# Gate products of every second expert pair moved into the pair before

**Profile.** One profiled execution on the slowest core, in us unless ns is written; L12 is line 12 of the kernel. 1 busy time (PEld: TensorE's weight loads), 2 busy tenths in 40 slices (PEclk: granted clock), 3 DMA queues, 4 the chain that ended last, 5 costly groups with the idle time before them and its releaser, 6 DMA issues.

```text
span 1140.0 us, 14419 instructions
## 1 busy us (share of the span) xinstructions
PE 1090.0 (96%) x5534; PEld 637.2 (56%) x5534; DVE 569.8 (50%) x1083; ACT 329.8 (29%) x535; POOL 42.6 (4%) x77
## 2 busy tenths in 40 slices
PE   7999999999999999999999999999999999999992
PEld 5877656645443434335888855555787443434330
DVE  5677586646223323228675255648747323333225
ACT  5335256514111111114434324316523211111111
POOL 1300000000000000000000000111000000000000
PEclk9999999999999999999999999999999999999996
DMA  9434371956599999993324459997548699999961
GB/s 322 138 117 151 127 289 73 369 223 270 212 428 381 432 429 427 429 409 122 122 102 146 148 221 332 322 349 262 203 192 320 261 430 406 430 427 430 427 293 47
DMA packets 62890, 319.72 MB, mean 280 GB/s; under 512 B 5026, under 2 KB 5058, under 8 KB 50418
## 3 DMA queue, kind: packets, MB, share of 16 engines
q1 hardware_dynamic: 54386, 288.93, 63.9%
q0 software_dynamic: 8160, 28.80, 6.8%
q10 hardware_dynamic: 288, 1.23, 0.3%
HBM read 296.05 MB, written 22.89 MB: 280 GB/s over the span
## 4 chain that ended last, share of the span: by engine, by line
PE 86%; DVE 6%; DMA 5%; issue 1%; ACT 1%; SPq 0%; POOL 0%; DVEq 0%; ACTq 0%; POOLq 0%
PE bank L1178 30%; PE bank L1006 18%; PE bank L1035 9%; PE bank L966 4%; DMA ring<-in_w_exp_up 3%; PE bank L1499 3%; PE bank L1245 2%; PE bank L978 2%; PE bank L979 1%; PE bank L944 1%; PE bank L1489 1%; PE bank L1516 1%; PE bank L1314 1%; PE bank L1413 1%; PE bank L1399 1%
## 5 line engine op out<-in xcount | busy, mean ns | idle before, releaser
L1178 PE MATMUL bank<-ring_parts,XTt_parts 128*128 128x512 f32 x576 | 181.3, 396 | 0.3 <-DVE ring L2497 0.3
L1178 PE MATMUL bank<-ring_parts 128*128 128x512 f32 x576 | 180.7, 392 | 0.0
L1006 PE MATMUL bank<-ring,XTt 128*64 128x512 f32 x768 | 168.6, 593 | 2.3 <-DMA ring<-in_w_exp_up 2.3
L1178 PEld LDWEIGHTS bank<-ring_parts,XTt_parts 128*128 128x128 f32 x576 | 106.2, 188 | 30.1 <-issue 8.3
L1178 PEld LDWEIGHTS bank<-ring_parts 128*128 128x128 f32 x576 | 107.4, 188 | 24.1 <-issue 1.8
L1006 PEld LDWEIGHTS bank<-ring,XTt 128*64 128x64 f32 x768 | 55.4, 137 | 109.0 <-issue 107.3
L1035 PE MATMUL bank<-ring,arena 128*64 128x512 f32 x512 | 114.8, 601 | 0.6 <-DMA ring<-in_w_exp_down 0.6
L2047 DVE TENSOR_TENSOR arena<-XTt,bank 128x512 f32<-128x512 f32 x16 | 17.3, 1080 | 194.4 <-PE bank L1006 194.4
L707 DVE TENSOR_TENSOR ring_parts<-ring,ring_parts 128x4096 fp32r<-128x4096 f32 x21 | 92.7, 4420 | 22.8 <-ACT ring_parts L696 22.8
L696 ACT ACTIVATE ring_parts<-ring 128x4096 fp32r<-128x4096 f32 (+1 forms) x29 | 84.3, 2913 | 12.6 <-DMA ring<-in_w_in_ret 6.7
L1668 ACT ACTIVATE arena<-bank 128x512 f32<-128x512 f32 (+6 forms) x116 | 53.5, 489 | 89.1 <-PE bank L1178 49.8
(11 more groups left out here) (263 smaller groups left out, 1288.9 us busy)
## 6 DMA issues: line engine op xcount, KB each, us to landing
ring<-in_w_exp_down SPq DMA_DIRECT2D x32, 2048.0 KB, 13.8
ring<-in_w_exp_up SPq DMA_DIRECT2D x32, 2048.0 KB, 14.8
ring<-in_w_exp_gate SPq DMA_DIRECT2D x16, 2048.0 KB, 14.4
arena<-in_w_exp_gate SPq DMA_DIRECT2D x16, 2048.0 KB, 19.5
ring<-in_w_in_ret SPq DMA_DIRECT2D x12, 2048.0 KB, 9.4
ring<-in_state_ret SPq DMA_DIRECT2D x16, 1024.0 KB, 6.7
out_state_s<-ring POOLq DMA_DIRECT2D x16, 1024.0 KB, 6.1
ring<-in_w_in_attn SPq DMA_DIRECT2D x5, 2048.0 KB, 8.2
```

The costliest lines, as they stand in the source:

```text
L1006: last = pe.matmul(ps[64 * j:64 * j + 64, :], xs[:, k, x0:x0 + 64], w[:, k, :], start=(k == 0), stop=(k == KC - 1))
L1178: last = pe.matmul(ps[:, 0:width], x(t, a, k), w[c][:, k, 0:width], **at)
```

**Old kernel.**

| what | before |
|---|---|
| median of 3 runs (1141.17, 1317.33, 1144.89) | 1144.89 us |
| span of the profiled execution (its own time is not listed beside it) | 1140.0 us |
| TensorE matmuls, busy | 1090.0 us (96%) |
| weight loads of TensorE, busy | 637.2 us (56%) |
| VectorE busy | 569.8 us (50%) |
| ScalarE busy | 329.8 us (29%) |
| gate and up products (L1006), busy | 168.6 us + 56.3 us |
| down products (L1035), busy | 114.8 us |
| read from and written to HBM over the span | 280 GB/s |

**Computes.**

```python
def moe_tokens(xt, w_router, b_router, w_gate, w_up, w_down):
    ...
    gate = jnp.sum(jax.nn.one_hot(eidx, N_EXPERTS, dtype=F32) * gw[..., None], axis=1)
    h = jax.nn.silu(jnp.einsum('nd,edf->nef', xt, w_gate)) * jnp.einsum('nd,edf->nef', xt, w_up)
    return jnp.einsum('nef,efd->nd', h * gate[:, :, None].astype(h.dtype), w_down)
```

**Change tried.** The gate product of an odd pair no longer opens that pair. Its first four of eight steps stand behind the up product of the even pair before it, and the other four behind that pair's `gturn` and second part of the scatter, ahead of its down product. ScalarE's silu of it moves accordingly, behind the copy of the turned gates. The sync engine asks for the weights in a matching order.

```diff
--- before.py
+++ after.py
@@ -754,19 +754,35 @@
                     sp.wait_ge(sto_stored[c], RH * 16)
             for j in range(2):
                 sp.dma_start(extra[j].rearrange("p (k n) -> p k n", k=KC), expert_weights(L, 0, 2 + j)).then_inc(extra_landed[j], 16)
-            for p in range(1, 3):
+
+            def gates(p):
                 for j in range(2):
-                    expert_load(sp, L, j, p + 1, 1 - p % 2)
-                for j in range(2, 6):
+                    expert_load(sp, L, j, p, p % 2)
+
+            def ups(p):
+                for j in range(2, 4):
                     expert_load(sp, L, j, p)
-            for p in range(3, NPAIR - 1):
-                for j in (2, 3, 0, 4, 5, 1):
-                    if j < 2:
-                        expert_load(sp, L, j, p + 1, 1 - p % 2)
-                    else:
-                        expert_load(sp, L, j, p)
-            for j in range(2, 6):
-                expert_load(sp, L, j, NPAIR - 1)
+
+            def downs(p):
+                for j in range(4, 6):
+                    expert_load(sp, L, j, p)
+
+            gates(2)
+            ups(1)
+            gates(3)
+            downs(1)
+            ups(2)
+            downs(2)
+            ups(3)
+            gates(4)
+            downs(3)
+            for p in range(4, NPAIR):
+                ups(p)
+                if p % 2 == 0:
+                    gates(p + 1)
+                downs(p)
+                if p % 2 and p < NPAIR - 1:
+                    gates(p + 1)
 
         def overflow_loads(sp, L):
             S = over[L]
@@ -983,29 +999,42 @@
                 nemptied(lambda x: ("down", L, x - 1, 1), p)
                 scatter(p, lambda x: x - 1, range(3))
 
-            def pair(p, parity, half, group, first=False, final=False):
-                def columns_there(q):
-                    b, n = nth_group(lambda x, q=q: ("gather", L, x, q), group)
-                    pe.wait_ge(bank_free[b], n + 1)
-
-                if not parity and not first:
-                    for q in range(4):
-                        columns_there(q)
-                for what in range(2):
-                    ps = nfill(lambda x: (("gate", "up")[what], L, x), p)
+            def columns_there(q, group):
+                b, n = nth_group(lambda x, q=q: ("gather", L, x, q), group)
+                pe.wait_ge(bank_free[b], n + 1)
+
+            def first_products(what, p, parity, half, lines=range(KC), ahead=lambda k: None):
+
+                bk = USE[("gate", "up")[what], L, 0][0]
+                if lines[0] == 0:
+                    nfill(lambda x: (("gate", "up")[what], L, x), p)
                     for j in range(2):
                         wait_expert_landed(pe, L, 2 * what + j, p, parity, half)
-                    for k in range(KC):
-                        if first and what == 0 and k % 2 == 0:
-                            if 0 < k < KC - 2:
-                                gather(0, [k // 2 + 1])
-                            columns_there(k // 2)
-                        for j in range(2):
-                            w = extra[j].rearrange("p (k n) -> p k n", k=KC) if parity and what == 0 else expert_slot(2 * what + j)
-                            x0 = 128 * parity + 64 * j
-                            last = pe.matmul(ps[64 * j:64 * j + 64, :], xs[:, k, x0:x0 + 64], w[:, k, :],
-                                             start=(k == 0), stop=(k == KC - 1))
-                    last.then_inc(full((("gate", "up")[what], L, 0)), 1)
+                for k in lines:
+                    ahead(k)
+                    for j in range(2):
+                        w = extra[j].rearrange("p (k n) -> p k n", k=KC) if parity and what == 0 else expert_slot(2 * what + j)
+                        x0 = 128 * parity + 64 * j
+                        last = pe.matmul(bank[bk][64 * j:64 * j + 64, :], xs[:, k, x0:x0 + 64], w[:, k, :],
+                                         start=(k == 0), stop=(k == KC - 1))
+                if lines[-1] == KC - 1:
+                    last.then_inc(bank_full[bk], 1)
+
+            def gathered_ahead(k):
+                if k % 2 == 0:
+                    if 0 < k < KC - 2:
+                        gather(0, [k // 2 + 1])
+                    columns_there(k // 2, 0)
+
+            def pair(p, parity, half, group, following=None, first=False, final=False):
+                if not parity:
+                    if not first:
+                        for q in range(4):
+                            columns_there(q, group)
+                    first_products(0, p, 0, half, ahead=gathered_ahead if first else lambda k: None)
+                first_products(1, p, parity, half)
+                if not parity:
+                    first_products(0, *following, lines=range(KC // 2))
                 if parity and not final:
                     gather(group + 1)
                 elif not first:
@@ -1025,6 +1054,8 @@
                 last.then_inc(full(("gturn", L, 0)), 1)
                 if not first:
                     scatter(p, lambda x: x - 1, range(3, 6))
+                if not parity:
+                    first_products(0, *following, lines=range(KC // 2, KC))
                 nemptied(lambda x: ("hturn", L, x), p)
                 for j in range(2):
                     wait_expert_landed(pe, L, 4 + j, p, parity, half)
@@ -1042,10 +1073,10 @@
                 pe.matmul(bank[b][:, :], C["ident"], com[:, 0:512], start=True, stop=True)
             pe.wait_ge(x_rest, 4 * (L + 1))
             gather(0, range(2))
-            pair(0, 0, 0, 0, first=True)
+            pair(0, 0, 0, 0, following=(1, 1, 0), first=True)
             with pe.Fori(0, NPAIR // 2 - 1) as i:
                 pair(i * 2 + 1, 1, i, i)
-                pair(i * 2 + 2, 0, i + 1, i + 1)
+                pair(i * 2 + 2, 0, i + 1, i + 1, following=(i * 2 + 3, 1, i + 1))
             any_over = overflow_any(pe, L)
             pair(NPAIR - 1, 1, NPAIR // 2 - 1, NPAIR // 2 - 1, final=True)
             nemptied(lambda x: ("gturn", L, x), NPAIR - 1)
@@ -1615,12 +1646,16 @@
                     act.activation(xs[:, 2 * q:2 * q + 2, :], bank[b][:, :].rearrange("p (c s) -> p c s", c=2),
                                    ACT.Copy).then_inc(bank_free[b], 1)
 
-            def pair(p, gathered=None):
+            def gated(p):
                 ps, free = nth_full(lambda x: ("gate", L, x), p)
                 if not (isinstance(p, int) and p == 0):
                     b, n = nth(lambda x: ("up", L, x), p)
                     act.wait_ge(bank_free[b], n)
                 act.activation(sil, ps[:, :], ACT.Silu).then_inc(free, 1)
+
+            def pair(p, parity, following=None, gathered=None):
+                if not parity:
+                    gated(p)
                 if gathered is not None:
                     columns_in(gathered)
                 ps, free = nth_full(lambda x: ("hturn", L, x), p)
@@ -1632,17 +1667,19 @@
                 act.activation(GT[:, :], ps[:, 0:TOK], ACT.Copy, accum_out=gs).then_inc(free, 1)
                 b, n = nth(lambda x: ("gturn", L, x), p)
                 act.wait_ge(bank_free[b], n + 1)
+                if not parity:
+                    gated(following)
                 for h in range(2):
                     ps, free = nth_full(lambda x, h=h: ("down", L, x, h), p)
                     act.activation(single(ys[:, h * 512:(h + 1) * 512]), ps[:, :], ACT.Identity, scale=gs).then_inc(ys_high, 1)
 
             columns_in(0)
-            pair(0)
+            pair(0, 0, following=1)
             with act.Fori(0, NPAIR // 2 - 1) as i:
-                pair(i * 2 + 1, i + 1)
-                pair(i * 2 + 2)
+                pair(i * 2 + 1, 1, gathered=i + 1)
+                pair(i * 2 + 2, 0, following=i * 2 + 3)
             any_over = overflow_any(act, L)
-            pair(NPAIR - 1)
+            pair(NPAIR - 1, 1)
 
             S = over[L]
```

**Forecast.** The prediction took TensorE and the weight transfers as almost level, with gains limited by the transfers. Closed gaps less an emptier queue gave 1.5 to 2 us a layer, 3.5 us in all: 1141 us from 1144.9, range 1134 to 1149 us.

**Outcome.** Change in run time: +1.7%.

The kernel after takes 1162.47 us (median of four runs, 1160.14 to 1167.19). The kernel before, with a fourth run of 1144.67 us, takes 1144.78 us. The ratio of after to before, taken over the runs and not from the two medians, is 1.0172, with a 95% interval of 1.0147 to 1.0197: slower by 1.7%. The one run of 1317.33 us of the kernel before was disturbed and stands outside the ratio. The profiled execution took 1160.92 us with a span of 1159.2 us, 19.2 us above the span of before.

A forecast was written before the change was run, and what follows sets the result against it.

The forecast's parts named there:

- TensorE and the transfers run almost level: Expert stages: TensorE waits little (1.5, 1.1 and 3.6 us in the first), transfers run at 0.92, 0.96, then 1.00.
- a gain of TensorE is worth only what it lets the transfers gain: Expert stages: time saved on TensorE counts only as far as the weight transfers gain from it.
- The prediction's 235 us a layer at 428 GB/s: Expert weights: a layer's 48 transfers of 2 MB were claimed to take about 235 us at that rate.
- the wait of 1.1 us for the hidden product: First pair, first layer's expert stage: half a gate product, about 3.5 us, would cover this wait of TensorE.
- the 3.6 us for the turned hidden rows: First expert stage, five waits: would stay, as the gates' turn still follows the hidden rows' turn in the same bank.
- early gaps of 2.4 and 1.8 us: Transfers early in the stage: 0.08 of 30 us and 0.04 of 45 us idle, closable by odd gate buffers freed earlier.
- The second gap: Transfers in the 45 us after the stage's first 30 us: 0.04 idle, 1.8 us, expected to be closable.
- the last down weights are asked for up to 7 us later: Stage end: last gate product moves ahead of the previous pair's down product; queue may run empty about 2 us.
- The way to be slower that the prediction named: Expert stages: earlier-needed gate weights and late last down request add some 5 us of waits a layer, 1154 us; chance 0.02.

**Why the prediction was wrong.**

The prediction was 1141 us, a small gain, with a range of 1134 to 1149 us; measured were 1162.47 us, 1.7% slower. The main cause of the outcome is that TensorE waits for expert weights: 9.9 and 10.3 us in the two expert stages, against 1.9 and 0.9 us before. With half of every weight transfer left out, the changed kernel has no such wait and takes 1134.78 us. So the products in their new order are not slower; the weights for them come later.

They come later for two reasons, both set by when a buffer is free and where its request stands. The program counts pairs from 0, so its odd pairs are the second, fourth, sixth and eighth.

- **The new order of requests, the larger part.** The sync engine asks for weights in program order, and a request that waits for its buffer holds up those behind it. The change put both gate pieces of the seventh pair behind the down weights of the sixth; one of the two used to stand ahead of them. Around 430 us that left only the up weights to ask for in 18.8 us, and the transfers fell to a share of 0.55. At the start of a layer the fourth pair's gate weights stood ahead of the second pair's down weights, which came 5.0 us late. With the requests in one order for all pairs (up, next gate, down, with the early ones sorted by need) and the products as the change has them, the ratio to the kernel before falls from 1.0172 to 1.0069. The Trainium skill, page "DMA: Bandwidth & Descriptors", section "Anatomy of one DMA — SWDGE (gpsimd) path", states that DMA engines don't wait on semaphores, and that such a wait happens on the issuing sequencer ahead of dispatch. The trace agrees for the sync engine's queue: gate requests whose buffers were free at about 413 us left at 440.06 us, right behind the down requests of 439.21 us.
- **The shorter stretch for the down weights of odd pairs.** Down weights have one set of buffers. It comes free when one down product ends and is read when the next begins. The moved gate product, 6.9 us, used to lie in that stretch; without it 22.4 us became 15.5 us, while two pieces with nothing ahead of them took 12.9 us to land. With the one order of requests for all pairs, all waits for weights of the first stage stand at the down products of odd pairs (7.4 us). With the second half of the gate product put behind the down product as well, the stretch is 19.0 us (429.84 to 448.88 without the wait), and the ratio falls to 1.0029 (0.4% less, with intervals that just meet). These waits are 2.6 us there, read from an execution 5.8 us faster than that run's median. The 0.3% that then remains was not taken apart.

Now the prediction step by step.

- **That TensorE and the transfers run almost level: right. That a gain of TensorE is worth only what it lets the transfers gain was drawn too sharply.** The prediction's 235 us a layer at 428 GB/s counts all 48 transfers; 40 of them are asked for within a stage, which at that rate is 196 us of the 205.4 us that the first stage took before. With half transfers the same stage took 200.4 us. So the two are within a few us of each other, and neither has much to spare. The Trainium skill, page "DMA: Bandwidth & Descriptors", section "Where 436 GB/s comes from", puts the ceiling of a core's SBUF ports at 435.2 GB/s. The trace agrees: in stretches of 25 us and more at full share (0.99 to 1.01), the rows of both kernels stand at 417 to 431 GB/s.
- **That the wait of 1.1 us for the hidden product is covered and the 3.6 us for the turned hidden rows stay: right.** The first is gone from the trace, the other is 3.6 us in five waits as before. The first down product, which had run slowly after the first wait, is faster as well (8.51 us before, 7.04 us after).
- **That the buffers of the odd gates come free earlier, so that early gaps of 2.4 and 1.8 us close and carry the gain: wrong.** This is the step that failed first. The 2.4 us, read from a share of 0.92 between 300 and 330 us, was not a gap that buffers could close. It lies ahead of the first request of the stage, at 301.88 us, and from 310 to 360 us the transfers of the kernel before were full (their rows stand below). The second gap grew. The requests for the odd gates did move up (315.11 us against 327.40 us), but ahead of the second pair's down weights, which are needed sooner; the down product waited 5.0 us, and what its end sets free was asked for later. The share between 330 and 375 us fell from 0.96 to 0.88, from 1.8 to 5.4 us of idle transfers. The prediction gave the new order of requests no cost and no reason for that.

```profile
301.88 0.81 SPq L744 DMA_DIRECT2D ring<-in_w_exp_gate  x2
```

```profile
300.00:310.00 10.00, 8.87 (x44) 2.85 (x40) 1.03 (x1) 0.78 (x2) 0.00 (x0) 1.00 0.74 282
310.00:320.00 10.00, 9.22 (x39) 3.29 (x40) 1.69 (x5) 1.81 (x4) 0.00 (x0) 0.83 1.00 429
```

- **That the last down weights are asked for up to 7 us later, with about 2 us of empty queue: right for the last pair, and left out for the others.** In the first stage they were asked for 27.5 us before its end and are now asked for 20.2 us before it, and the last down product waits 0.6 us (1.4 us in the second stage). The same shortening holds for the fourth and the sixth pair. I looked at the end of the stage, where the chain of waits ends, and not at the stretch from free buffer to first read in the middle.
- **The way to be slower that the prediction named pointed the right way, with a mechanism that holds in small part.** It had gate weights needed earlier and a late request of the last down weights, with 5 us more of waits a layer and 1154 us, a time that its own range left out. Measured were 8.0 and 9.4 us more. Gate weights and the last down weights make only 1.7 and 2.5 us of the waits; the rest is for the second pair's down weights (5.0 and 3.8 us) and for up weights (3.2 and 4.1 us). Its price also lacked the clock: after the wait of 5.0 us a down product took 8.78 us, and so did an up product after a wait of 2.7 us, where others take 7.0 to 7.1 us.

For the first stage the sum closes: 8.0 us more of waits for weights, 3.5 us for two products at the lower clock (twice 8.78 − 7.04), less 1.1 us for the wait that went and 1.5 us for the first down product, makes 8.9 us; the stage is 9.2 us longer.

**What to carry to other kernels.**

In a stage whose transfers are nearly full, moving a product changes two things besides its own waits: when its buffer comes free, and how long other buffers have between being freed and being read. Write down both times for each buffer, in every pair of the period, and compare the shortest stretch with the measured landing time of its transfer; here the down buffers had 15.5 us, and 12.9 us of landing left 2.6 us for anything queued ahead. Then list the requests of one queue by when they may leave and when they are needed: one that waits long must not stand ahead of one that is ready, and one that is ready must not stand ahead of one that is needed much sooner.

**What the runs showed of the hardware.**

A wait for weights often cost more than its own length. The granted clock of TensorE, after the wait of 5.0 us (kernel after, 340 to 350 us):

```profile
340.00:350.00 10.00, 7.41 (x28) 2.52 (x30) 0.75 (x1) 0.69 (x1) 0.00 (x0) 0.83 1.00 424
```

A mean of 0.83 means that for part of these 10 us the lower of the two levels (1.2 GHz) was granted. It is a loss of 1.7 us, which is what the product took longer (8.78 against 7.09 us). TensorE had waited for weights just before.

The length of the wait alone does not decide it. In the kernel after and in the run with one pair of its requests moved (the second pair's down weights ahead of the fourth pair's gate weights), the same up product waited 2.71 us, and took 8.78 us in the one and 7.09 us in the other:

```profile
471.47 8.78 PE L1018 MATMUL bank<-ring,XTt 128*64 128x512 f32 x32 [2.71 <-DMA ring<-in_w_exp_up]
```

```profile
475.48 7.09 PE L1018 MATMUL bank<-ring,XTt 128*64 128x512 f32 x32 [2.71 <-DMA ring<-in_w_exp_up]
```

With one order of requests for all pairs, a product took 9.82 us after a wait of 3.48 us, and another 7.09 us after one of 2.09 us. In the kernel before, the first down product was slow after waits of only 1.1 and 0.8 us, with a granted clock of 0.83 between 310 and 320 us:

```profile
311.98 8.51 PE L1035 MATMUL bank<-ring,arena 128*64 128x512 f32 x32
```

What else decides it, no run here shows.
